# The mixer's output gain in the rows of w_out, and a split softplus in the stick-breaking attention

**Trace summary.** The page is one execution under the profiler, slowest core; times in us unless marked ns, Lnnn a source line. Parts: engine busy times, 40 slices in busy tenths (PEclk is TensorE's granted clock), DMA queues, the critical chain, the costliest instruction groups (busy, mean ns, idle before and its releaser), DMA issues. The chain is left out here.

```text
span 2930.7 us, 45514 instructions
## 1 busy us (share of the span) xinstructions
PE 2849.1 (97%) x13376; PEld 2305.2 (79%) x13376; DVE 2311.1 (79%) x4958; ACT 1535.0 (52%) x2194; POOL 1797.9 (61%) x1700
## 2 busy tenths in 40 slices
PE   8999689999999999999999999999999999999996
PEld 5788645878888888888878888888888888888885
DVE  6633364645678788888449999999999999999998
ACT  5210465232333322323237777777777777777775
POOL 0002354220777777887757777777777777777775
PEclk9999899999999999999999999999999999999999
DMA  7710670233333333334458888999898888888888
GB/s 276 236 46 27 252 287 22 73 116 123 123 119 110 107 118 133 112 97 141 147 205 313 316 313 313 322 323 318 314 320 313 309 313 318 313 309 315 318 311 245
DMA packets 246161, 643.89 MB, mean 220 GB/s; under 512 B 56400, under 2 KB 59056, under 8 KB 244912
## 3 DMA queue, kind: packets, MB, share of 16 engines
q1 hardware_dynamic: 137840, 367.40, 34.4%
q0 software_dynamic: 108224, 275.35, 28.2%
HBM read 566.35 MB, written 75.76 MB: 219 GB/s over the span
## 5 line engine op out<-in xcount | busy, mean ns | idle before, releaser
L2515 ACT ACTIVATE ex_prod<-ex_ring,ex_present 128x512 f32<-128x512 f32 x1024 | 694.4, 687 | 287.8 <-DVE total L2598 283.3
L2598 DVE TENSOR_TENSOR total<-total,ex_prod 128x512 f32<-128x512 f32 x1016 | 670.2, 681 | 22.1 <-ACT ex_prod L2515 22.1
L2028 POOL DMA_INDIRECT gate_scratch<-ro_dense_gate,ro_dense_place x512 | 573.0, 1119 | 163.0 <-issue 154.3
L2414 POOL DMA_INDIRECT ex_ring<-peer_v_dram,sp_row x512 | 523.0, 1021 | 196.8 <-issue 117.9
L2409 POOL DMA_INDIRECT ex_pick<-act_scratch,sp_place x512 | 511.5, 999 | 173.0 <-issue 156.2
L2464 PE MATMUL ex_dots<-h_hi_b,px_uhi 128*128 128x512 f32 x1024 | 399.6, 390 | 2.5 <-PEq L1985 2.5
L1832 PE MATMUL ra_dots<-h_hi_a,px_uhi 128*128 128x512 f32 x1024 | 399.9, 391 | 0.0
L2464 PE MATMUL ex_dots<-h_lo_b,px_uhi 128*128 128x512 f32 x1024 | 399.3, 390 | 0.0
L1832 PE MATMUL ra_dots<-h_lo_a,px_uhi 128*128 128x512 f32 x1024 | 398.5, 389 | 0.0
L1821 DVE SCALAR_TENSOR_TENSOR px_ulo<-px_uhi,px_u 128x512 fp32r<-128x512 f32 x256 | 172.7, 716 | 197.5 <-ACT px_uhi L1814 193.5
L1844 ACT ACTIVATE ra_act<-ra_dots 128x512 f32<-128x512 f32 x128 | 76.6, 598 | 480.3 <-PE ra_dots L1836 480.3
(11 more groups left out here) (368 smaller groups left out, 5202.0 us busy)
## 6 DMA issues: line engine op xcount, KB each, us to landing
px_u<-peer_u_dram SPq DMA_DIRECT2D x256, 512.0 KB, 5.2
px_v<-peer_v_dram SPq DMA_DIRECT2D x128, 512.0 KB, 7.2
gate_scratch<-clear_zeros SPq DMA_DIRECT2D x16, 2048.0 KB, 18.5
act_scratch<-ra_act SPq DMA_DIRECT2D x128, 256.0 KB, 2.1
ex_g<-gate_scratch SPq DMA_DIRECT2D x128, 256.0 KB
w_in_raw<-w_ada_dram SPq DMA_DIRECT2D x64, 256.0 KB, 3.4
ro_raw<-w_peer_q_dram SPq DMA_DIRECT2D x8, 1024.0 KB, 5.3
gate_scratch<-ro_dense_gate,ro_dense_place POOLq DMA_INDIRECT x512
```

The lines of the kernel that those rows point to most:

```text
L2028: nc.gpsimd.indirect_dma_start(elements, bass.IndirectOffsetOnAxis(ap=places[:, i:i + 1], axis=0), dense_gate[:, t, q:q + 1], None).then_i ...
L2414: nc.gpsimd.indirect_dma_start(ring[:, i], None, rows, bass.IndirectOffsetOnAxis(ap=which[:, RING * s + i:RING * s + i + 1], axis=0)).then ...
L2515: nc.scalar.activation(prod[:, h], ring[:, i, h * HALF:(h + 1) * HALF], ACT.Copy, scale=present[:, b, i:i + 1]).then_inc(prod_ready, 1)
L2598: nc.vector.tensor_tensor(total[:, t, at], total[:, t, at], prod[:, h], ALU.add).then_inc(row_added, 1)
```

**Timings so far.**

- time, median of 3: 2932.18 us (2931.82 to 2933.05)
- the profiled execution: 2932.43 us, span 2930.7 us
- PE busy: 2849.1 us (97%)
- DVE busy: 2311.1 us (79%)
- POOL busy: 1797.9 us (61%)
- ACT busy: 1535.0 us (52%)

**Reference program.**

```python
def stick_breaking_attention(q, k, v):
    ...
        z = jnp.einsum('bthd,bshd->bhts', q[:, q0:q1], k[:, :q1], preferred_element_type=F32) * scale
        ...
        log_keep = jnp.where(mask, jax.nn.log_sigmoid(-z), 0.0)
        log_surv = lax.cumsum(log_keep, axis=3, reverse=True) - log_keep
        w = jnp.where(mask, jnp.exp(jax.nn.log_sigmoid(z) + log_surv), 0.0)
        outs.append(jnp.einsum('bhts,bshd->bthd', w.astype(v.dtype), v[:, :q1]))
...
def hybrid_mixer(h, w_in, g_q, g_k, sinks, w_gla_a, b_gla_a, g_out, w_out):
    ...
    o_sb = stick_breaking_attention(heads(sb_q, SB_HEADS), heads(sb_k, SB_HEADS), heads(sb_v, SB_HEADS))
    o_swa = swa_sink_attention(heads(swa_q, SWA_HEADS), heads(swa_k, SWA_KV_HEADS),
                               heads(swa_v, SWA_KV_HEADS), g_q, g_k, sinks)
    ...
    g_sb, g_swa, g_gla = jnp.split(g_out, [SB_W, SB_W + SWA_QW])
    o_sb = rms_norm(o_sb, g_sb.reshape(SB_HEADS, HEAD_DIM)).reshape(B, S, SB_W)
    o_swa = rms_norm(o_swa, g_swa.reshape(SWA_HEADS, HEAD_DIM)).reshape(B, S, SWA_QW)
    o_gla = rms_norm(o_gla, g_gla.reshape(GLA_HEADS, GLA_DV)).reshape(B, S, GLA_VW) * jax.nn.silu(gla_g)
    return jnp.concatenate([o_sb, o_swa, o_gla], axis=-1) @ w_out
```

**Patch.** The gain `g_mix_out` is no longer multiplied into the outputs of the three groups but into the rows of `w_out`, where these are split into high and low part. GpSimd's gate products in the gated stage no longer wait for the loads of the sliding stage. The clearing is dealt out 2, 4, 10 instead of 5, 3, 8. In the sliding window TensorE turns tile m+1 ahead of the values of tile m, and VectorE finishes tiles three behind. In the sticks the softplus is split into a rounded high part (ScalarE) and a low part (VectorE), each multiplied with a rounded triangle; the carried sum goes ahead of these products; scores run three units ahead; VectorE caps unit u+2 ahead of softplus u+1.

```diff
-SLIDING_IN = 10 * 16
+SLIDING_IN = 9 * 16
...
     with ExitStack() as ctx:
         sb, ps, sem = allocators(nc, ctx)
-        soft = sb("sb_soft", [P, DEPTH, 2, HALF])
+        soft, sp_lo = split_in_place(nc, ctx, "sb_soft", [P, DEPTH, 2, HALF])
+        sp_hi = [nc.alloc_sbuf_tensor_at("sb_p_hi_even", [P, 2, HALF], F32R, offset=wide_row_at),
+                 sb("sb_p_hi_odd", [P, 2, HALF], F32R)]
+        tri = sb("sb_tri", [P, P], F32R)
         sp_sb = sb("sb_p", [P, 2, 2, HALF])
...
                     mm.then_inc(z_ready, 1)
+                def carry(u):
+                    if carried(u) < HALF:
+                        pe.wait_ge(p_ready, u + 1)
+                        pe.wait_ge(run_ready, runs[u])
+                        for head in range(2):
+                            nc.tensor.matmul(z[u % DEPTH][:, head, carried(u):], k.neg_ones[:],
+                                             run[:, u % 2, head, carried(u):], start=False, stop=False,
+                                             skip_group_check=True)
+
                 def log_weights(u):
...
                             nc.tensor.matmul(z[u % DEPTH][:, head, own], k.ident[:], k.sb_far[:], start=False,
                                              stop=False, skip_group_check=True)
-                        mm = nc.tensor.matmul(z[u % DEPTH][:, head, a:], k.neg_tri[:], sp_sb[:, u % 2, head, a:],
-                                              start=False, stop=carried(u) >= HALF, skip_group_check=True)
-                    if carried(u) < HALF:
-                        pe.wait_ge(run_ready, runs[u])
-                        for head in range(2):
-                            mm = nc.tensor.matmul(z[u % DEPTH][:, head, carried(u):], k.neg_ones[:],
-                                                  run[:, u % 2, head, carried(u):], start=False, stop=True,
-                                                  skip_group_check=True)
+                    pe.wait_ge(p_hi, u + 1)
+                    for head in range(2):
+                        nc.tensor.matmul(z[u % DEPTH][:, head, a:], tri[:], sp_hi[u % 2][:, head, a:],
+                                         start=False, stop=False, skip_group_check=True)
+                    pe.wait_ge(p_lo, u + 1)
+                    for head in range(2):
+                        mm = nc.tensor.matmul(z[u % DEPTH][:, head, a:], tri[:], sp_lo[:, u % DEPTH, head, a:],
+                                              start=False, stop=True, skip_group_check=True)
                     mm.then_inc(logw_ready, 1)
...
                                              start=kk == HEAD_BLOCKS and a is hi and b is whi, stop=False)
-                scores(0)
-                scores(1)
+                for u in range(DEPTH):
+                    scores(u)
                 for u in range(len(units)):
                     if u == LAST:
                         turn_rest(0)
                         turn_rest(1)
                     log_weights(u)
-                    if u + 2 < len(units):
-                        scores(u + 2)
                     if u >= 1:
                         values(u - 1)
+                    if u + 1 < len(units):
+                        carry(u + 1)
+                    if u + DEPTH < len(units):
+                        scores(u + DEPTH)
                     if u - 3 in part_end:
...
                     dve.wait_ge(l_ready, u + 1)
                     if u >= 2:
-                        dve.wait_ge(logw_ready, u - 1)
+                        dve.wait_ge(p_lo, u - 1)
                         if runs[u - 1]:
...
                     last.then_inc(p_ready, 1)
+                def low_part(u):
+                    a = first_column(u)
+                    dve.wait_ge(p_hi, u + 1)
+                    nc.vector.tensor_tensor(sp_lo[:, u % DEPTH, :, a:], sp_sb[:, u % 2, :, a:],
+                                            sp_hi[u % 2][:, :, a:].bitcast(F32), ALU.subtract).then_inc(p_lo, 1)
+
                 def scale_heads(i):
                     dve.wait_ge(head_rooted, i + 1)
-                    if i == 0:
-                        dve.wait_ge(k.head_gain_in, 16)
                     dve.wait_ge(o_out, i + 1)
-                    nc.vector.scalar_tensor_tensor(heads[i], heads[i], k.head_gain[:, parts[i][0]:parts[i][0] + 1],
-                                                   tiles(head_root[:, i % 2]), ALU.mult, ALU.mult).then_inc(head_scaled, 1)
+                    nc.vector.tensor_tensor(heads[i], heads[i], tiles(head_root[:, i % 2]), ALU.mult).then_inc(head_scaled, 1)
                 def low_weights(q):
                     dve.wait_ge(whi_ready, q + 1)
-                    at = slice(q * KQ, (q + 1) * KQ)
-                    nc.vector.tensor_tensor(wlo[:, at], wraw[:, at], whi[:, at].bitcast(F32),
-                                            ALU.subtract).then_inc(wlo_ready, 1)
+                    for kk in range(q * KQ, (q + 1) * KQ):
+                        last = nc.vector.scalar_tensor_tensor(wlo[:, kk], wraw[:, kk], k.mix_gain[:, kk:kk + 1],
+                                                              whi[:, kk].bitcast(F32), ALU.mult, ALU.subtract)
+                    last.then_inc(wlo_ready, 1)
...
                 cap(1)
                 softplus(0)
+                low_part(0)
                 for u in range(len(units)):
+                    if u + 2 < len(units):
+                        if u >= 1:
+                            dve.wait_ge(logw_ready, u)
+                        cap(u + 2)
                     if u + 1 < len(units):
                         softplus(u + 1)
-                    if u + 2 < len(units):
-                        if u >= 1:
-                            dve.wait_ge(p_ready, u)
-                        cap(u + 2)
                     if u - 6 in part_end:
                         scale_heads(part_end.index(u - 6))
                     if SPLIT_FROM + 2 <= u < SPLIT_FROM + 2 + PIECES:
                         low_weights(u - SPLIT_FROM - 2)
+                    if u + 1 < len(units):
+                        low_part(u + 1)
                     if 1 <= u <= NT // 2:
...
                 def scale(m, part):
-                    groups = ((o[:, m, H * HD:2 * H * HD], 0, k.mix_gain[:, H * HD:2 * H * HD]),
-                              (o[:, m, 2 * H * HD:D], H, tm[:, m, TM_GG:TM_GG + H * DV]))
-                    for a, g0, by in groups:
-                        if part == 0:
+                    sliding, gated = o[:, m, H * HD:2 * H * HD], o[:, m, 2 * H * HD:D]
+                    if part == 0:
+                        for a, g0 in ((sliding, 0), (gated, H)):
                             heads = a.rearrange("p (g c) -> p g c", g=H)
                             r = rstd[:, m, g0:g0 + H].unsqueeze(2).to_broadcast(list(heads.shape))
                             nc.gpsimd.tensor_tensor(heads, heads, r, ALU.mult).then_inc(scaled, 1)
-                        else:
-                            nc.gpsimd.tensor_tensor(a, a, by, ALU.mult).then_inc(rest_scaled, 1)
+                    else:
+                        nc.gpsimd.tensor_tensor(gated, gated, tm[:, m, TM_GG:TM_GG + H * DV],
+                                                ALU.mult).then_inc(rest_scaled, 1)
...
                     nc.scalar.activation(root, root, ACT.Exp, scale=-0.5).then_inc(head_rooted, 1)
+                def high_part(u):
+                    a = first_column(u)
+                    act.wait_ge(p_ready, u + 1)
+                    if u >= 2:
+                        act.wait_ge(logw_ready, u - 1)
+                    nc.scalar.activation(sp_hi[u % 2][:, :, a:], sp_sb[:, u % 2, :, a:], ACT.Copy).then_inc(p_hi, 1)
+
                 load_exp_and_ln(nc)
+                nc.scalar.activation(tri[:], k.neg_tri[:], ACT.Copy)
                 log1p(0)
                 log1p(1)
+                high_part(0)
                 for u in range(len(units)):
...
                         act.wait_ge(pv_done, u - 1)
                     nc.scalar.activation(w[:, u % 2, :, a:], z[u % DEPTH][:, :, a:], ACT.Exp).then_inc(w_ready, 1)
+                    if u + 1 < len(units):
+                        high_part(u + 1)
                     if u + 2 < len(units):
                         log1p(u + 2)
                     if SPLIT_FROM <= u < SPLIT_FROM + PIECES:
                         act.wait_ge(w_out.arrived[0], 16)
-                        at = slice((u - SPLIT_FROM) * KQ, (u - SPLIT_FROM + 1) * KQ)
-                        nc.scalar.activation(whi[:, at], wraw[:, at], ACT.Copy).then_inc(whi_ready, 1)
+                        act.wait_ge(k.mix_gain_in, 16)
+                        for kk in range((u - SPLIT_FROM) * KQ, (u - SPLIT_FROM + 1) * KQ):
+                            last = nc.scalar.activation(whi[:, kk], wraw[:, kk], ACT.Copy, scale=k.mix_gain[:, kk:kk + 1])
+                        last.then_inc(whi_ready, 1)
                     if u - 1 in part_end:
```

(70 more changed lines are left out.)

**Effect.** About level: a run takes 0.24% more time than it did.

| | before | after |
|---|---|---|
| time, median of 9 | 2932.95 us (2931.66 to 2940.75) | 2940.33 us (2937.27 to 2944.89) |
| ratio | | 1.0024, 95% interval 1.0015 to 1.0032 |
| span of the profiled execution | 2930.7 us | 2939.0 us |
| DVE busy | 2311.1 us | 2342.2 us |
| ACT busy | 1535.0 us | 1555.0 us |

The account below looks back on a forecast made before the run. It took TensorE to bound the sticks and GpSimd to come last at the gated stage's barrier. Gains of 11, 2 and 8 us less 1 made 20 us, so 2912 us, range 2902 to 2922; faster 0.93.

Parts of the forecast that it names:

- The barrier of the gated stage: Gated stage's end: GpSimd, last at the barrier, loses its load wait and half its sixteen products; 11 us gained.
- Turning a tile ahead in the window: Sliding stage, where ScalarE and TensorE wait for each other: turning a tile ahead of the values product gains 2 us.
- The triangle with rounded operands: Sticks, TensorE: four passes fall from 1.98 to about 0.9 us, so a full unit could fall from 5.70 to 4.7.
- scores three units ahead hide most of the high and the low part: Sticks: early scores hide most of the added ScalarE copy and VectorE subtraction; about 5.2 us a full unit, 8 us gained.
- strongest counter-case: Sticks: both new parts in series in each of 24 units, 43 us lost, 13 won, 2962 us; slower had 0.02.
- Scaling w_out by rows: Scaling of w_out's rows, partly on ScalarE: may give back 1 us of the gain.

**Why the prediction was wrong.**

The forecast was 2912 us, 20 us faster; the kernel became 7.4 us slower, 2940.33 against 2932.95. What follows takes the terms of its sum in turn. A unit's length is the time between the starts of successive exponentials to weights on ScalarE.

- **The barrier of the gated stage, 11 us: right.** Without the wait for the window's loads and with half of the products, GpSimd ends ahead of ScalarE, and TensorE's idle time at the barrier fell from 12.93 to 0.94 us. The stage became 11.3 us shorter. No run parts the wait, the products and the clearing transfers that also left this stage.
- **Turning a tile ahead in the window, 2 us: right in kind, 3.3 measured** (33.2 to 29.9). TensorE's waits for ScalarE in that stage fell from 9.6 to 7.4 us; its granted clock was also a little higher, 0.84 for 0.81. With the attention loop of before put back and all else changed, the kernel took 2921.79 us, ratio 0.9969 (0.9957 to 0.9982) to before: the changes outside that loop together are a real gain.
- **The triangle with rounded operands, 1.0 us less in a full unit: right in kind, 0.7 measured.** The sum set 0.9 us, four starts of 0.23, against 1.98, which also holds the end of the last pass, where the next product already runs. Counted alike, up to the start of the next product, the four passes fell from 1.82 to 1.13 us, or from 0.46 to 0.28 a pass.
- **That scores three units ahead hide most of the high and the low part, so that the sticks gain 8 us: the step that failed.** The sticks lost 18.1 us, from 120.1 to 138.2; full units were to take 5.2 us, and units 15 to 18 took 5.87 on the mean (5.64 before). The durations were about right: on 128x1024 the high part took 1.05 us and the low part 1.79 on the mean, for a forecast of 1.04 and up to 1.74. Running further ahead hid nothing of the time that VectorE's own queue took. In the trace VectorE takes its work in the order of the program, so between the softplus and the low part of a unit it stands idle while ScalarE makes the high part (21.3 us over the 24 units), and then subtracts (34.9 us). It was busy for 72.3 of 120.1 us before and for 102.8 of 138.2 after. The sum counted the low part as latency and left out what stands behind it on the same engine. The strongest counter-case, both parts in series in every unit at 2962 us, had the right direction and too simple a price: the late full units about break even, the first ones pay through the side work in the same queue.
- **Scaling w_out by rows, 1 us lost: not separable.** The stretch behind the sticks took 138.9 us against 137.8, but 135.4 with the scaling and the attention loop of before; the granted clock there was 0.98 in the first two and 1.00 in the third.

**The main cause is VectorE's low part with its wait for the high part.** With the subtraction left out and everything else of the new loop kept (TensorE multiplying the high part twice instead), the sticks took 122.1 us instead of 138.2 and the kernel 2926.51 us, ratio 0.9968 (0.9956 to 0.9979) to before. That is 16.1 of the 18.1 us lost. It does not tell the subtraction's own time from the idle time ahead of it, as both went together.

Where it bit is not in the full units late in the stage, where the saved passes about pay for it (units 16 to 19: 22.96 us before, 22.16 after), but in units 1 to 5, 26.05 us before and 37.11 after (26.63 without the low part). There VectorE also forms sums of squares whose end releases GpSimd's next squares; GpSimd's running sum stands behind those squares, and TensorE's carried product, the one with the running sum of earlier blocks, waits for that: 3.53 us in unit 3, 3.02 in unit 5. No single part of this circle accounts for it. With the sums moved ahead of the cap the sticks still took 136.4 us, with the sums cut to a copy of 8 columns 136.9, with the carried product behind the triangle again 141.6 (in the slowest of its ten executions), with cap and softplus in the old order 137.0; the waits went to other engines or units. The four kernels' times, 1.0007, 1.0001, 1.0012 and 1.0018 of before, lie below the changed kernel's 1.0024, and none near the 0.9968 without the low part.

The granted clock added to it. From 379.7 to 406.3 us, units 3 to 5, the rows of the changed kernel and then those of the kernel without the low part for the same units show (length; busy time of TensorE matmul, weight load, VectorE, ScalarE, GpSimd; granted clock, DMA share, GB/s):

```profile
379.70:406.30 26.60, 19.40 (x55) 7.23 (x56) 18.64 (x24) 12.01 (x13) 17.37 (x12) 0.81 1.05 409
```

```profile
372.30:390.50 18.20, 15.05 (x55) 6.15 (x56) 13.53 (x20) 11.98 (x13) 14.59 (x11) 1.00 1.05 406
```

The 55 matmul instructions of either kernel kept TensorE busy 4.35 us longer in the first, at a mean granted clock of 0.81 instead of 1.00. In the changed kernel's timeline two carried products of one shape stand close together:

```profile
399.29 3.75 PE L886 MATMUL po_y<-sb_run,neg_ones 128*128 128x512 f32 x4 [3.02 <-POOL sb_run L1100]
...
407.58 1.99 PE L886 MATMUL ro_q_ps<-sb_run,neg_ones 128*128 128x512 f32 x4 [0.39 <-DVE sb_p L984]
```

The first came after 3.02 us of idling and ran at the lower of the two levels, 1.2 GHz (granted clock 0.50 from 399.2 to 403.1 us), the second at 2.4 GHz (1.00 from 407.5 to 409.6). So of the 8.4 us that these units lost to the low part, about half is TensorE running slower after it had waited.

Left open: what the high part, the new order and scores three ahead do together. Without the low part the new loop should have been faster than the old one, by the shorter triangle; its sticks took 122.1 us against 120.1, or 120.9 with the old loop among the same other changes. Its last unit, 7.13 us against 5.29, is most of the difference; by the trace, the transposes for the product with w_out now stand behind the last carried product, where before they filled the wait for the last softplus. That product came after 2.04 us of idling and took 2.79 us at a granted clock of 0.55, against 1.45 us at 1.00 before. The units 20 to 23 of the changed kernel, 2.8 us longer than before, lose most of this without the low part too (2.1).

**What to carry to other kernels.**

Trading TensorE passes for a split costs work on the engines that make the parts; price it by what the queue of each of these engines holds in the round, the idle time at its own waits included, and not by the length of the chain. Then ask what stands behind the new instruction in its queue and whom that releases: here a subtraction of 1.2 us and the wait ahead of it held up two other engines. Where a round is shared with side work (sums, squares, scalings), look at the rounds that carry it, not at the mean one.

**What the runs showed of the hardware.**

A subtraction of two SBUF operands on VectorE was stretched by GpSimd's additions. Alone, the low part of 128x1024 took 1.23 us; with an addition of GpSimd in flight it took 2.40, in the changed kernel:

```profile
383.72 1.23 DVE L995 TENSOR_TENSOR sb_soft_low<-sb_p,sb_p_hi_odd 128x1024 fp32r<-128x1024 f32 x1 [1.12 <-ACT sb_p_hi_odd L1141]
...
457.79 2.36 POOL L1100 TENSOR_TENSOR sb_run<-sb_run,sb_p 128x1024 f32<-128x1024 f32 x1 [1.20 <-DVE sb_p L984]
...
458.83 2.40 DVE L995 TENSOR_TENSOR sb_soft_low<-sb_p,sb_p_hi_even 128x1024 fp32r<-128x1024 f32 x1 [1.12 <-ACT sb_p_hi_even L1141]
```

GpSimd's addition ends at 460.15, and the low part ends 1.08 us after that, as if it had begun only then. The low part of the next unit, 2.04 us long, also ended 1.08 us after an addition. Softplus, whose first operand lies in PSUM, took 1.21 us throughout on 128x1024. The Trainium skill, "SBUF — State Buffer", section "Who interferes with whom", says that a VectorE instruction with two SBUF inputs contends with a GpSimd instruction that reads SBUF, over a port pair that it calls an exclusive lock. The trace agrees, with 2.40 us against 1.23. No run here took this stretch away by itself, so its share in the 16.1 us is not measured; over the twelve low parts of 128x1024, 1.79 us on the mean, it is about 12 x 0.56 = 6.7 us of VectorE's time, an estimate from these rows.
